# Four key tiles loaded in turns with the first weight unit, x's own rows asked for earlier, and x1 made in halves

**Trace summary.** How to read it: one execution, slowest core, us unless ns; L and a number is a source line. 1 busy time by engine, 2 the same in 40 slices (tenths; PEclk the granted TensorE clock), 3 DMA queues, 4 the chain that set the end, 5 groups by cost and what they waited for, 6 DMA issues and landing times.

```text
span 240.0 us, 3078 instructions; the slowest of 8 cores (220.4 to 240.0 us)
## 1 busy us (share of the span) xinstructions
PE 223.2 (93%) x1284; PEld 145.7 (61%) x1284; DVE 67.1 (28%) x118; ACT 59.6 (25%) x96; POOL 5.0 (2%) x13
## 2 busy tenths in 40 slices
PE   3769999999999999999999999996599999999992
PEld 2558863888896398886236888754533463544661
DVE  0255689684012640022397000021121100101002
ACT  3237416732552030211351042322010000000001
POOL 0000000000000000000000000130000000000000
PEclk9999999889999888998899999999769999999999
DMA  5999999999999349994999879999999999999401
GB/s 159 231 371 418 339 305 361 358 336 350 347 348 339 143 111 333 329 337 147 294 298 313 309 250 326 291 332 282 353 354 335 348 341 356 332 419 424 174 0 53
DMA packets 11813, 71.07 MB, mean 296 GB/s; under 512 B 1648, under 2 KB 1904, under 8 KB 3984
## 3 DMA queue, kind: packets, MB, share of 16 engines
q1 hardware_dynamic: 10944, 68.04, 82.9%
q10 hardware_dynamic: 432, 1.57, 2.2%
q0 software_dynamic: 416, 1.18, 1.8%
HBM read 70.14 MB, written 0.66 MB: 295 GB/s over the span
## 4 chain that ended last, share of the span: by engine, by line
PE 85%; DMA 10%; ACT 1%; ACTq 1%; POOL 1%; DVE 1%; issue 1%; DVEq 0%
PE bank L374 23%; PE bank L385 12%; PE bank L656 6%; PE bank L657 6%; PE bank L661 6%; DMA keys_x_res_c<-in_x_c 6%; DMA x_all<-in_xk 4%; PE bank L640 3%; PE bank L636 3%; PE bank L635 3%; PE bank L621 3%; PE bank L614 2%; PE bank L617 2%; PE bank L496 2%; PE bank L442 2%; PE bank L722 1%
## 5 line engine op out<-in xcount | busy, mean ns | idle before, releaser
L374 PE MATMUL bank<-keys_w,keys_x_st_c 128*64 128x512 f32 x128 | 30.5, 623 | 0.0
L656 PE MATMUL bank<-keys_hi,keys_hT_hi 128*128 128x512 f32 x64 | 26.4, 413 | 0.0
L657 PE MATMUL bank<-keys_hi,keys_hT_lo 128*128 128x512 f32 x64 | 25.7, 402 | 0.0
L385 PE MATMUL bank<-keys_w,keys_h_c 128*64 128x256 f32 x208 | 23.2, 379 | 0.0
L385 PEld LDWEIGHTS bank<-keys_w,keys_h_c 128*64 128x64 f32 x208 | 14.9, 137 | 8.4 <-issue 1.3
L374 PEld LDWEIGHTS bank<-keys_w,keys_x_st_c 128*64 128x64 f32 x128 | 9.1, 143 | 16.5 <-issue 16.2
L661 PE MATMUL bank<-keys_lo,keys_hT_hi 128*128 128x512 f32 x64 | 17.7, 400 | 0.0
L1045 ACT ACTIVATE keys_hi<-keys_w 128x2048 fp32r<-128x2048 f32 x5 | 9.5, 1909 | 28.3 <-PE bank L640 23.2
L374 PE MATMUL bank<-keys_w,keys_h_own 128*64 128x512 f32 x72 | 16.3, 601 | 0.0
L1641 DVE TENSOR_SCALAR keys_u_c<-bank 128x512 f32<-128x512 f32 x4 | 2.8, 692 | 42.4 <-PE bank L374 42.4
L656 PEld LDWEIGHTS bank<-keys_hi,keys_hT_hi 128*128 128x128 f32 x64 | 12.5, 196 | 3.2 <-issue 0.8
(11 more groups left out here) (161 smaller groups left out, 261.4 us busy)
## 6 DMA issues: line engine op xcount, KB each, us to landing
keys_w<-in_w_shared SPq DMA_DIRECT2D x40, 1024.0 KB, 17.2
keys_w<-in_w_heads SPq DMA_DIRECT2D x9, 1024.0 KB, 20.9
first<-in_w_shared SPq DMA_DIRECT2D x9, 1024.0 KB, 25.4
first<-in_w_heads SPq DMA_DIRECT2D x2, 1024.0 KB, 15.4
x_all<-in_xk ACTq DMA_DIRECT2D x3, 512.0 KB, 11.4
first<-in_w_heads SPq DMA_DIRECT2D x4, 256.0 KB, 9.2
keys_probs<-in_bias SPq DMA_DIRECT2D x1, 1024.0 KB, 5.5
keys_w<-in_w_shared SPq DMA_DIRECT2D x2, 512.0 KB, 26.9
```

Of the source, the lines that this page charges most:

```text
L374: ins = pe.matmul(out[at:at + g.M, :], stationary(g, k), w[:, i, N * q:N * q + N], start=first and u == 0 and (i == 0 or g.split), stop=en ...
L385: ins = pe.matmul(outs_[n][g.M * q:g.M * q + g.M, 0:256], stationary(g, k), w[:, i, N * q + 256 * n:N * q + 256 * n + 256], start=first an ...
L656: pe.matmul(out[:], t["hT_hi"][:, j, P * i:P * i + P], hi[:, k, :], start=j == 0, stop=False)
L657: pe.matmul(out[:], t["hT_lo"][:, j, P * i:P * i + P], hi[:, k, :], start=False, stop=False)
```

**Timings so far.**

| | us |
|---|---|
| time, median (range) | 241.89 (240.26 to 242.33) |
| the profiled execution's own time | 241.88 |
| its span, core 6 (slowest; four key tiles) | 240.0 |
| core 4 (four key tiles) | 239.4 |
| core 0 (mixed) | 235.2 |
| cores 2 and 3 (three key tiles) | 227.1, 224.9 |
| cores 1, 5, 7 (one or two key tiles) | 220.4, 220.4, 221.4 |
| TensorE busy on core 6 | 223.2 (93%) |
| matmul busy on core 6 in 0 to 10, 10 to 15, 150 to 200 us | 5.80, 2.18, 44.77 |
| weight loads of core 0, share of its chain of waits | 53.9% |

**Task.**

```python
h   = rms_norm(x, g_mix_pre)
qa, ka, va, qr, kr, vr, gr, ga, gb = split(h @ w_in)        # 8 attention heads of 64, 4 retention heads of 128
A   = chunk_band_softmax_attention(qa, ka, va, bias)        # own chunk of 64 rows + up to 8 chunks before it
R   = group_norm(retention(rotary(qr), rotary(kr), vr)) * silu(gr)
m   = sigmoid(ga) * (A @ w_attn_out) + sigmoid(gb) * (R @ w_ret_out)
x1  = x + rms_norm(m @ w_o, g_mix_post)
f   = square(relu(rms_norm(x1, g_ffn_pre) @ w_up)) @ w_down  # d_ff = 4096
y   = x1 + rms_norm(f, g_ffn_post)
```

**Modification.**

- `X_FIRST` goes from 1024 to 2048, so that four key tiles of 512 rows (before: two) are loaded ahead of the role, in pieces of 512 columns that take turns with the quarters of the first unit. ScalarE's queue loads only tiles 4 to 7, in two pieces, no longer tiles 2 and 3. Every core runs these first loads, whatever its number of rows.
- On cores with three or four key tiles, the gain row `g_mix` and x's own rows (`x_res`) are asked for when the probabilities have been transposed (`p_tr`); before, when the attention sums were done and behind the stores of `v_own` and `k_own`. The store of `k_own` goes last. The scratch memory is laid out in another order for that.
- x1 of the key cores is computed in rows, in two halves, by VectorE; four plain transposes on TensorE turn it. The residual products (L547) and the products with the diagonal (L555) go away. ScalarE's squares of x1 now wait for both halves.
- The first transposes of the merged rows move ahead of the last products of the second half of the attention output.

```diff
-X_FIRST = 1024
+X_FIRST = 2048
@@ Role
-        self.pieces = {512: [(0, 1, (0,)), (1, 2, (1,))], 384: [(0, 2, (0, 1))], ...
-        self.pieces += [(j, j + 2, (2 + i,)) for i, j in enumerate(range(self.x_first, KT, 2))]
+        self.pieces = {512: [(i, i + 1, (i,)) for i in range(4)] + [(4, 6, (4,)), (6, 8, (5,))], 384: [(0, 1, (0,)), (1, 3, (1, 2)), (3, 5, (2, 3)), (5, 8, (4,))],
+                       256: [(2 * i, 2 * i + 2, (i,)) for i in range(4)], 128: [(0, 4, (0,)), (4, 8, (1,))], 96: [(0, 2, (0,)), (2, 8, (0, 1))]}[self.NK]
@@ attention_out
+                        if not r.mixed and n == 1 and k == PAIRS - 1:
+                            merged_transposes(g, 0)
@@ tensor_program
-            def x1_residual():
-                pe.wait_ge(sm("x_res_in"), 16)
-                outs_ = [take(X1_BANKS[i], (sm("x1_st"), i + 1)) for i in range(4)]
-                for i in range(4):
-                    pe.matmul(outs_[i][:, 0:P], t["x_res_c"][:, P * i:P * i + P], ident, start=True, stop=False)
-                return outs_
-            def x1_columns(outs_):
-                pe.wait_ge(sm("WO_out"), 2)
-                pe.wait_ge(sm("diag"), 2)
-                for i in range(4):
-                    pe.matmul(outs_[i][:, 0:P], t["zr_c"][:, P * i:P * i + P], t["gb_c"][:, 0:P], start=False, stop=True).then_inc(sm("x1_tr"), 1)
+            def x1_turned():
+                for i in range(4):
+                    if i % 2 == 0:
+                        pe.wait_ge(sm("x1"), i // 2 + 1)
+                    out = take(X1_BANKS[i], (sm("x1_st"), i + 1))
+                    pe.transpose(out[:, 0:P], t["x1_c"][:, P * i:P * i + P], ident).then_inc(sm("x1_tr"), 1)
...
-                merged_transposes(c, 0)
...
-                x1_outs = x1_residual()
                 halved_row_sums("mix_ss", 0)
-                x1_columns(x1_outs)
+                x1_turned()
@@ scalar_program
-            later = [x for x in r.pieces if x[2][0] >= 2]
+            later = [x for x in r.pieces if x[2][0] >= 4]
...
-            if not r.mixed:
-                keys(0)
...
-                            keys(1 + k)
+                            keys(k)
@@ vector_program, x1_alone
-                dve.tensor_scalar(t["gb_c"][:, 0:P], t["consts"][:, 0:P], C(t, "mix_rs_c", every), None, ALU.mult).then_inc(sm("diag"), 1)
+                dve.wait_ge(sm("x_res_in"), 16)
+                for n in range(2):
+                    cut = slice(256 * n, 256 * n + 256)
+                    dve.scalar_tensor_tensor(t["x1_c"][:, cut], t["zr_c"][:, cut], C(t, "mix_rs_c", every), t["x_res_c"][:, cut], ALU.mult, ALU.add).then_inc(sm("x1"), 1)
                 for i in range(4):
                     dve.wait_ge(sm("x1_tr"), i + 1)
...
-                dve.wait_ge(sm("x_res_in"), 16)
-                dve.scalar_tensor_tensor(t["x1_c"][:], t["zr_c"][:], C(t, "mix_rs_c", every), t["x_res_c"][:], ALU.mult, ALU.add).then_inc(sm("x1"), 1)
-                dve.wait_ge(sm("x1"), 1)
@@ gpsimd_program
+                if TN >= 3:
+                    pool.wait_ge(sm("p_tr"), PAIRS)
+                    gain_row("g_mix", 0, r.groups[0])
+                    residual(r.groups[0])
                 pool.wait_ge(sm("V_out"), 1)
                 pool.dma_start(outs["v_own"][0:own, :], t["V"][0:own, 0, :]).then_inc(sm("v_away"), 16)
+            pool.wait_ge(sm("pv_s"), 1) if r.mixed else pool.wait_ge(sm("pv_mm"), PAIRS)
+            if TN < 3:
+                for g in r.groups:
+                    gain_row("g_mix", 0, g)
+                    residual(g)
+            for g in r.groups:
+                gain_row("g_ffn", 1, g)
+            if not r.mixed:
                 pool.wait_ge(sm("k_own"), 1)
                 pool.dma_start(outs["k_own"][0:own, :], t["k_own"][0:own, :]).then_inc(sm("k_away"), 16)
-            pool.wait_ge(sm("pv_s"), 1) if r.mixed else pool.wait_ge(sm("pv_mm"), PAIRS)
-            for g in r.groups:
-                gain_row("g_mix", 0, g)
-                residual(g)
-            for g in r.groups:
-                gain_row("g_ffn", 1, g)
@@ before_role
             def first_keys(i):
-                half = X_FIRST // 2
-                sp.dma_start(common["x_all"][:, half * i:half * i + half], a["xk"][:, half * i:half * i + half]).then_inc(sm(f"xk_in{i}"), 16)
+                sp.dma_start(common["x_all"][:, N * i:N * i + N], a["xk"][:, N * i:N * i + N]).then_inc(sm(f"xk_in{i}"), 16)
...
             first_weights(0)
-            first_keys(1)
             for j in range(1, 4):
+                first_keys(j)
                 first_weights(j)
```

More of the change, by code:

```diff
@@ L72, in __init__ @@
         self.x_first = min(KT, X_FIRST // self.NK)
-        self.pieces = {512: [(0, 1, (0,)), (1, 2, (1,))], 384: [(0, 2, (0, 1))], 256: [(0, 2, (0,)), (2, 4, (1,))], 128: [(0, 4, (0,)), (4, 8, (1,))],
-                       96: [(0, 2, (0,)), (2, 8, (0, 1))]}[self.NK]
-        self.pieces += [(j, j + 2, (2 + i,)) for i, j in enumerate(range(self.x_first, KT, 2))]
+        self.pieces = {512: [(i, i + 1, (i,)) for i in range(4)] + [(4, 6, (4,)), (6, 8, (5,))], 384: [(0, 1, (0,)), (1, 3, (1, 2)), (3, 5, (2, 3)), (5, 8, (4,))],
+                       256: [(2 * i, 2 * i + 2, (i,)) for i in range(4)], 128: [(0, 4, (0,)), (4, 8, (1,))], 96: [(0, 2, (0,)), (2, 8, (0, 1))]}[self.NK]
     def piece(self, j):
@@ L131, in layout @@
             NK, TN, own = r.NK, r.tn, r.own
-            x = top0 - 4 * r.x_first * NK
-            at = X_FIRST - r.x_first * NK
+            at = X_FIRST - r.x_first * NK if r.x_first < KT else 0
+            x = top0 - 4 * (X_FIRST - at)
             t["xk"] = common["x_all"][:, at:at + KT * NK].rearrange("p (j n) -> p j n", j=KT)
-            region(x + 4 * KT * NK - top0)
+            region(max(0, x + 4 * KT * NK - top0))
             put("h_own", [P, KT, own])
@@ L169, in late @@
                 for g in r.groups:
-                    for names, shape in ((("m_st", "h0"), [P, 4, 2, g.M]), (("x1_st",), [P, 4, 2, g.M]), (("h1",), [P, 4, 2, g.M]),
-                                         (("x_res", "u0"), [P, N]), (("u1",), [P, N]), (("x1",), [P, N]), (("g_ffn",), [P, N]), (("g_mix",), [P, N])):
+                    for names, shape in ((("m_st", "h0"), [P, 4, 2, g.M]), (("x_res", "u0"), [P, N]), (("g_mix",), [P, N]), (("g_ffn",), [P, N]),
+                                         (("x1_st",), [P, 4, 2, g.M]), (("h1",), [P, 4, 2, g.M]), (("u1",), [P, N]), (("x1",), [P, N])):
                         for name in names:
@@ L579, in key_sums @@
             def key_sums():
-                pe.wait_ge(sm("ones_set"), 1)
+                pe.wait_ge(sm("tiles_set"), 1)
                 pe.wait_ge(sm("sq_sum"), 1)
@@ L1094, in q_out @@
                     return
-                act.wait_ge(sm("q_zero"), 1)
+                act.wait_ge(sm("tiles_set"), 2)
                 for h in range(2):
@@ L1162, in x1_squares @@
             def x1_squares(g):
-                act.wait_ge(sm("x1"), nth(r, g))
+                act.wait_ge(sm("x1"), nth(r, g) if r.mixed else 2)
                 act.activation(t[f"waste_{g.name}"][rows_of(g), :], t[f"x1_{g.name}"][rows_of(g), :], ACT.Square, accum_out=C(t, f"x1_ss_{g.name}", rows_of(g)))\
@@ L1881, in gpsimd_program @@
             t, raw, slots = memory[r.name]
-            own = r.own
-            pool.memset(t["ones"][:], 1.0).then_inc(sm("ones_set"), 1)
+            own, TN = r.own, r.tn
+            pool.memset(t["ones"][:], 1.0).then_inc(sm("tiles_set"), 1)
             if r.mixed:
-                pool.memset(t["q_s"][:], 0.0).then_inc(sm("q_zero"), 1)
+                pool.memset(t["q_s"][:], 0.0).then_inc(sm("tiles_set"), 1)
             def residual(g):
@@ L2081, in early @@
 def early(xk, rows):
-    n = min(KT, X_FIRST // rows) * rows
+    n = min(KT, X_FIRST // rows)
+    at = X_FIRST - n * rows if n < KT else 0
     out = np.zeros((P, KT * SEQ), np.float32)
-    out[:, X_FIRST - n:X_FIRST + xk.shape[1] - n] = xk
+    out[:, at:at + xk.shape[1]] = xk
     return out
```

**Effect.** Slower: a run takes 1.2% more time than it did.

The change made the kernel slower. It took 242.27 us (median of 13 runs, 240.88 to 243.96), the kernel before 240.35 us (13 runs, 238.34 to 243.24); the ratio is 1.0115, 95% interval 1.0085 to 1.0145. The profiled execution took 243.02 us, with a longest span of 241.2. In all 13 runs core 0, the mixed one, was the slowest.

What follows compares the result with a forecast made beforehand. TensorE idle time bounded the key cores, bytes core 0. With the key cores near 232 us, core 0 near 237 sets the end; 1.9 us above the longest span gives about 238.5 us, range 235.7 to 240.6.

Steps and rivals of the forecast that it cites:

- That core 0 becomes the slowest core: Whole kernel: core 0 waits for bytes and loads 0.5 MB more, so it ends slowest, near 237 us.
- How far core 0 was from setting the end: End of the kernel: core 0 took 235.2 us before; the key cores should end near 232 us of span.
- The size of core 0's rise: Core 0's first loads: 0.5 MB more costs 1.5 us at 342 GB/s or 2.9 us at 179 GB/s.
- 2.3 us gained at the start of the key cores: First unit: key tile 2 sooner, correction product starts near 16.4 instead of 18.84, about 2.3 us gained.
- 5.2 us gained before the feed-forward: Before the feed-forward: x's own rows already there, first up unit near 169.3 instead of 174.49, about 5.2 us gained.
- near 232 us of span: End of the cores with four key tiles: span forecast after the gains at the start and before the feed-forward.
- The rival that the key cores take bandwidth from core 0: Core 0's stream: 0.5 MB and other cores' earlier weight traffic delay it 5 us or more; time 242.5 us, no separate chance.

**Why the prediction was wrong.**

**The outcome and its cause.** A gain of 1.4% was forecast (238.5 us from 241.89) and a loss of 1.15% measured (242.27 us beside 240.35). The main cause is the first loads. They run ahead of the branch into the roles, so that core 0 (the mixed core: the prompt's first chunk and the sample), which needs 768 columns of the transposed input x, loads 2048 in place of 1024: 70.82 MB read in place of 70.30. Core 0 is bound by its weight stream from beginning to end (DMA engines 99 to 100% busy from 25 to 200 us), so that what is put in front of the stream comes out at its end. Three measurements isolate it. With the first loads alone the kernel took 1.0146 of the time before (1.007 to 1.0221), and core 0 went from 234.3 to 237.2 us. With 0.5 MB added on core 0 alone, which nobody uses, core 0 rose to the same 237.2 us. And on one chip, with the rest of the change alone core 0 ended at 234.2 us, with the whole change at 237.3.

**That core 0 becomes the slowest core: right.** It was in all 13 runs of the result. The forecast saw the mechanism, that this core waits for bytes and gets 0.5 MB more.

**How far core 0 was from setting the end: this step failed first.** The forecast counted from 240.0 us for the key cores (cores 4 and 6, with four key tiles each) and 235.2 for core 0, the spans of one execution, and so believed that 3 to 5 us could be won before core 0 mattered. In that execution the key cores ran at a granted clock of 0.947 and 0.948; in the runs of the same kernel from which the following medians come it was 0.969 to 0.989 on these two cores. The slower key core is at 236.4 and core 0 at 235.1 us on one chip, 234.8 and 235.7 on another. There was about 1 us to win, or none: with only the part of the change before the feed-forward, which takes 5 us off the key cores and does not slow core 0, the kernel took 0.9954 of the time before (0.9907 to 1.0001). A core 0 that rises by 2 to 3 us from there makes the kernel slower. Part of the forecast gain was also the starting figure: 241.89 us was the median of three runs, 240.35 that of 13.

**The size of core 0's rise: too small on the chip of the result.** About 2 us were put in the sum (a rise from 235.2 to about 237; 237 and the 1.9 us between span and time are 238.9 and not 238.5). On the chip of the result core 0 ended at 240.7 us in the median, at least 2.2 us above the kernel before (worked out below) and 6.0 us in the two profiled executions. Elsewhere the 2 us were about right. Core 0 rose by 2.9 us with the first loads alone, 2.9 and 1.1 us with 0.5 MB of useless bytes in rows of 2 KB and of 4 KB, and 1.5 and 1.6 us with the whole change on two chips; with the whole change it ended 2.5 and 3.1 us later than with the part before the feed-forward alone. So the bytes at the rate of the steady stream, 1.5 us, are the low end of what was found, and at the 179 GB/s of the first microseconds, 2.9 us, the high end.

The traces show where it is lost. By 25 us core 0 had moved 7.0 to 7.4 MB in three executions without the new first loads and, less the 0.52 MB of no use to it, 6.1 to 6.8 MB in four with them: on average 0.8 MB behind, or 2.4 us at 336 GB/s. From 25 to 200 us the rates are nearly the same (337 to 339 GB/s without, 334 to 337 with). The loss does not lie in a lower rate from 3 to 9 us, which was 162 to 218 GB/s without and 156 to 216 with them, but in how long this slow stretch lasts. From 9 to 12 us it was 324 to 410 GB/s without and 242 to 307 with them. The pair of the result is the extreme one; before and after:

```profile
9.00:12.00 3.00, 0.00 (x0) 0.00 (x0) 1.17 (x3) 0.90 (x2) 0.00 (x0) 1.00 1.07 410
```

```profile
9.00:12.00 3.00, 0.00 (x0) 0.00 (x0) 1.86 (x4) 0.94 (x2) 0.00 (x0) 1.00 0.91 242
```

The added loads also hold up the queue itself: the last of the loads ahead of the role was issued on core 0 by 5.2 to 7.2 us without them and by 7.3 to 9.7 us with them. Whether the bytes, their rows of 2 KB or the number of loads make the price is not shown: 0.5 MB in rows of 2 KB and of 4 KB gave the same time of the kernel (239.00 us beside 237.83 before, and 238.99 beside 238.53).

Core 0's clock is not the cause. Its mean granted clock was 0.988 in the profiled execution before and 0.971 in the one after, but in the 13 runs of the changed kernel core 0 took 239.4 to 241.1 us at 0.968 and 240.9 and 242.0 us at 0.989 and 0.990.

**2.3 us gained at the start of the key cores: nothing of it reached their end.** The forecast took the arrival of key tile 2 for the limit, let the last quarter of the first weight unit land near 13 us, and had the correction product of that unit start near 16.4 (its own terms, 13, 0.6 and 2.3, give 15.9). In the profiled execution the last quarter was converted at 17.06 us, and the correction product started at 20.07 in place of 18.84 us. ScalarE's wait for x on core 6 fell from 8.1 to 2.7 us, its wait for the weights rose from 1.4 to 7.8 us: the same transfers have to come before the product can start. This start varies from execution to execution: with the new first loads it was 16.41 to 20.07 us (four executions, mean 18.8) and without them 18.84 to 22.14 (five, mean 20.3), so that a gain of 1 to 2 us at this place is neither shown nor excluded. At the end of these cores there is none. With the first loads alone the slower key core ended at 236.8 us, beside 235.1 before; and with the whole change it ended at 231.3, beside 229.9 with the part before the feed-forward alone.

**5.2 us gained before the feed-forward: right.** It was 5.6 us in the two profiled executions (7.94 us from the second squares to the first up unit, now 2.35), and 4.7 us between two executions on the second chip (7.33 and 2.59). With this part alone the slower key core came down by 5 us on two chips (235.1 to 230.0, 234.8 to 229.9). It was spent on cores that no longer set the end. That the key cores came out near 232 us of span as forecast is in part luck: one of the two gains did not come. Core 6 lost 7.6 us between the two profiled executions, of which the medians on the other chips show 5; the rest fits the low clock of the execution from which the forecast counted.

**The rival that the key cores take bandwidth from core 0: no sign of it.** With the part before the feed-forward alone the key cores ran 5 us ahead, and core 0 ended at 234.1 and 234.2 us, no later than before (234.3 and 235.7). The Trainium skill, page "HBM Reference", section "Specifications (TRN2)", states that the two cores of a pair share one memory domain, with about 358 GB/s for each when both stream. Core 0's 334 to 339 GB/s from 25 to 200 us lie below that figure, whatever cores 4 and 6 did. Which core is core 0's partner no run here shows.

**What stays open.** The level of core 0 with the same changed kernel was 240.7 us (12 runs) on the chip of the result, 236.6 (6 runs) and 237.3 us (5 runs) on two others, and the ratio to the kernel before 1.0115, 0.9992 and 1.0102. The cause of this difference between chips is not known, nor is why the change cost nothing on the second one. Core 0's spans in the kernel before are known on the first chip from one execution only, so how much of the 6.0 us seen there belongs to the change and how much to that execution can't be told; by the times of the 13 runs before, less the 1.84 us that lie between span and time, it can have been no higher than 238.5 us in the median run, which leaves at least 2.2 us. A kernel that leaves the useless bytes out of core 0 did not bring it back (237.0 us). Its DMA engines were only 51% busy from 6 to 9 us, as SyncE issued nothing from 3.0 to 6.95 us around its branch; a form without that hole was not tried. So it is shown that the new first loads slow core 0, but not that leaving out the useless part of them would mend it.

**What to carry to other kernels.**

When cores with different roles end close together, take the distance between them from several executions, with the granted clock beside each span, before counting a gain on the slowest: here 5 us in one trace were about 1 us or none in the medians. Code that runs ahead of the branch into the roles is paid by every core, and on a core that is bound by its stream from end to end bytes and holes in the queue at the start come out at the end: here 0.5 MB cost 1 to 3 us. Compare a kernel with the kernel before that was timed beside it, as core 0's median alone moved by 0.8 us between two groups of runs on one chip. Turning the order of loads that are all needed before a product can start moves the wait from one name to another; compare the sums of the waits (here 9.5 and 10.5 us), not the one that is longest.

**What had not been expected of the hardware.**

The rate of core 0's transfers at the start is far below its later rate although the DMA engines show as busy: it moved 179 GB/s at a DMA share of 0.84 from 3 to 9 us and 410 GB/s at 1.07 right behind it. The share of busy time alone does not tell how many bytes move. Around the branch into the role SyncE issues no loads for several microseconds: from 5.15 to 12.45 us on core 0 in the kernel before, and from 3.0 to 6.95 us where the branch came behind five loads, which left the DMA engines 51% busy from 6 to 9 us. And the same kernel stood at 240.7, 236.6 and 237.3 us on core 0 on three chips, a larger difference than the 1.15% that the change made.
